# A one-layer mixer and retrieval kernel: first pass in another order, one convolution chunk on GpSimd, the first head's picks in two steps of eight

### What is the reference?

```python
def hybrid_mixer(xn, ...):
    p = xn @ w_in                                  # q, k, v, o, gates, a, g
    h, C1, n1, m1 = mlstm_chunkwise(q, k, v, ...)
    h = h * sigmoid(o)
    u = a * sigmoid(g)
    c = depthwise_conv(concat(buf0, u), w_dw) + b_dw           # 31 taps, 512 channels
    c = silu(group_norm(c, gn_gain, gn_bias))
    return concat(h, c) @ w_out
def peer_ffn(xn, ...):
    sc1, i1 = top_k(q1 @ keys1.T, 16); sc2, i2 = top_k(q2 @ keys2.T, 16)   # per token and head, 8 heads
    top_sc, top_c = top_k(all pair sums of sc1 and sc2, 16)
    experts = i1[top_c // 16] * 128 + i2[top_c % 16]
    z = softmax(top_sc) * gelu(dot(x, u_tab[experts]))
    return sum(z * v_tab[experts])
x = x + hybrid_mixer(rmsnorm(x)); x = x + peer_ffn(rmsnorm(x)); y = rmsnorm(x)
```

### Which lines change?

It changes five things.

1. Order of the first pass. The four v projections come before the four o projections. The statistics of the first two convolution chunks come after all sixteen projections rather than after fifteen; those of the last two come ahead of the last two o projections. `output_first` does all of the recurrent half (k 0 to 3) for both PSUM banks, then the convolution half, where before it did so for the first bank only. ScalarE's sixteen copies of `spread_w` move from behind the gates to behind `silus`, and VectorE takes one of the two copies of the transposed tile 1 that ScalarE made.
2. VectorE convolves chunks 0 and 1 together and then chunk 2 alone; GpSimd convolves chunk 3, as a multiplication and an addition for each tap.
3. The first head of tile 1 is picked in two steps of eight (`first_eight`), with a gather's wait after each.
4. The waits on `picked` and `scores_read` are renumbered for the extra step.
5. The lists that weave the second pass are new.

```diff
-PAIRS = [(0, 1, 16, 0), (1, 1, 8, 16), (2, 1, 5, 24), (3, 1, 4, 29), (4, 1, 3, 33), (5, 3, 2, 36), (8, 8, 1, 42)]
-CAND = 50
+PAIRS = [(0, 1, 0, 16, 0), (1, 1, 0, 8, 16), (2, 1, 0, 5, 24), (3, 1, 0, 4, 29), (4, 1, 0, 3, 33), (5, 3, 0, 2, 36), (8, 8, 0, 1, 42)]
+CAND, FAR = 50, 42
+PAIRS_NEAR = [(0, 1, 0, 8, 0)] + PAIRS[1:-1]
+PAIRS_FAR = [(0, 1, 8, 8, 8)] + PAIRS[-1:]
...
+FIRST_IN = [*range(16), *range(20, 24), *range(16, 20)]
-CONV_RUNS = [(0, 1), (2, 3)]
+RUNS = [slice(0, 2), slice(2, 4)]
+CONV_RUNS = [(0, 1), (2,)]
+POOL_CHUNK = 3
...
-DVE_STEPS = ("r8 d10 r1 d12 r4 d14 g1 d14 r1 d4 r2 d3 r1 d2 r1 d2 r1 d5 r1 d1 r1 g1 d4 r1 d2 r1 d25 g1 d21 r1 d4 "
+DVE_STEPS = ("r8 d15 r1 d5 r4 d16 g1 d14 r1 d4 r1 d1 r1 d2 r1 d2 r1 d6 g1 d3 r1 d3 r1 d1 r1 d6 r1 d4 r1 d16 g1 d19 "
...
@@ GpSimd, ahead of the gathers @@
+            pool.wait_ge(ld_conv, 16 * 4)
+            pool.wait_ge(u_ready, 2)
+            out = cv[0][:, POOL_CHUNK, :]
+            products = [region[:, 2048 + 128 * i:2176 + 128 * i] for i in range(2)]
+            for j in range(TAPS):
+                win = up[:, POOL_CHUNK, j:j + PROMPT_W[0]]
+                if j == 0:
+                    step(pool.tensor_scalar(out, win, wdw[:, POOL_CHUNK, 0:1], bdw[:, POOL_CHUNK:POOL_CHUNK + 1], ALU.mult, ALU.add))
+                    continue
+                if j > 2:
+                    step.done(but=1)
+                step(pool.tensor_scalar(products[j % 2], win, wdw[:, POOL_CHUNK, j:j + 1], None, ALU.mult))
+                step.done()
+                ins = pool.tensor_tensor(out, out, products[j % 2], ALU.add)
+                if j < TAPS - 1:
+                    step(ins)
+            ins.then_inc(conv_pool, 1)
...
-                if (kind, n) == ("u", TOPK):
-                    pool.wait_ge(picked, 2)
+                if kind == "u" and n in (TOPK // 2, TOPK):
+                    pool.wait_ge(picked, n // (TOPK // 2) + 1)
@@ TensorE @@
+            def output_first():
+                pe.wait_ge(att_done, 1)
+                p = [job(("out", 0, i)) for i in range(2)]
+                for ks in (range(0, 4), range(4, 8)):
+                    if ks[0]:
+                        pe.wait_ge(mix_c, CC)
+                    for i in range(2):
+                        for j in range(4):
...
-            project_in(0, 4, 15)
+            project_in(0, 4, 16)
             by_group("mean", "first", 0)
-            project_in(0, 15, 16)
             scores_in_chunk(1)
...
-            project_in(0, 20, 24)
+            project_in(0, 20, 22)
             within_chunk(1)
             by_group("mean", "first", 1)
+            project_in(0, 22, 24)
             by_group("var", "first", 1)
@@ VectorE @@
-            convolutions([{3: lambda: gate_rows(0), 16: lambda: rows_after(0)},
-                          {8: lambda: centre("first", 0), 12: lambda: exponents(1), 18: heads_of_first,
-                           24: lambda: scale("first", 0)}])
-            centre("first", 1)
+            convolutions([{3: lambda: gate_rows(0), 20: lambda: gated(0, RUNS[1]), 26: lambda: rows_after(0)},
+                          {4: lambda: centre("first", 0), 12: lambda: exponents(1), 20: heads_of_first,
+                           28: lambda: scale("first", 0)}])
             evacuated(dve, ("gffn",))
             normalise(1)
+            centre("first", 1)
...
+            def first_eight():
+                s = [score_of(1, c) for c in range(2)]
...
+                near, far = slice(0, 8), slice(8, 16)
+                lists_of(near)
+                pairs(PAIRS_NEAR, q, 2)
+                step.done()
+                yield
+                best_of(near, FAR)
+                experts_at(near, FAR)
+                yield
+                for c in range(2):
+                    step(dve.match_replace(s[c], topv[:, c, near], s[c], LOW))
+                step.done()
+                lists_of(far)
+                pairs(PAIRS_FAR, q, 2)
+                step.done()
+                yield
+                step(dve.match_replace(cand[:, 0, :], best[:, 0, near], cand[:, 0, :], LOW))
+                step.done()
+                best_of(far, CAND)
+                experts_at(far, CAND)
+                yield
```

More of the change, by code:

```diff
@@ L50 @@
 Q_1 = OUT_1 + N_OUT
-UNITS = list(range(N_W)) + list(range(N_IN + N_OUT + 2 * EARLY)) + list(range(N_IN, N_IN + N_OUT)) + \
+FIRST_IN = [*range(16), *range(20, 24), *range(16, 20)]
+UNITS = FIRST_IN + list(range(N_IN, N_W)) + list(range(N_IN + N_OUT + 2 * EARLY)) + list(range(N_IN, N_IN + N_OUT)) + \
         [N_IN + N_OUT + 2 * head + side for head in [*range(EARLY, PH), *range(EARLY)] for side in range(2)]
@@ L58 @@
            [(kind, c) for kind in "kqov" for c in range(H)]
-CONV_RUNS = [(0, 1), (2, 3)]
+KINDS = [[KINDS_IN[i] for i in FIRST_IN], KINDS_IN]
+RUNS = [slice(0, 2), slice(2, 4)]
+CONV_RUNS = [(0, 1), (2,)]
+POOL_CHUNK = 3
 PART = 32
@@ L143, in order_of_banks @@
     jobs += [("gates", 0), ("gffn",)]
[L144 to L147, removed]
+    project(0, 4, 16)
+    jobs += [("mean", "first", 0), ("cols", 1)]
     project(0, 16, 18)
@@ L151, in order_of_banks @@
     jobs.append(("var", "first", 0))
-    project(0, 20, 24)
-    jobs += [("dens", 1), ("mean", "first", 1), ("var", "first", 1), ("hT", 1)]
+    project(0, 20, 22)
+    jobs += [("dens", 1), ("mean", "first", 1)]
+    project(0, 22, 24)
+    jobs += [("var", "first", 1), ("hT", 1)]
     outputs(0)
@@ L428, in build @@
         mix_c, conv_done, conv_s_done, hist_ready = sem("mix_c"), sem("conv_done"), sem("conv_s_done"), sem("hist_ready")
+        conv_pool = sem("conv_pool")
         rows_set, rows_exp = sem("rows_set"), sem("rows_exp")
@@ L463, in weight_job @@
             if i < N_IN:
-                return "in", n // N_W, i
+                return "in", n // N_W, n % N_W
             if n < N_W:
@@ L543, in _ @@
             sp.dma_start(o["conv_s"], hist_out).then_inc(out_s, 16)
-            sp.wait_ge(u_ready, 2 * len(CONV_RUNS))
+            sp.wait_ge(u_ready, 2 * len(RUNS))
             sp.dma_start(o["conv_p"], up[:, :, MAX_P:MAX_P + HIST]).then_inc(out_p, 16)
@@ L659, in _ @@
                     parts += 1
-                    pool.wait_ge(picked, parts + 1 if n else 1)
-                if (kind, n) == ("u", TOPK):
-                    pool.wait_ge(picked, 2)
+                    pool.wait_ge(picked, parts + 2 if n else 1)
+                if kind == "u" and n in (TOPK // 2, TOPK):
+                    pool.wait_ge(picked, n // (TOPK // 2) + 1)
                 if kind == "v" and n % PART == 0 and t:
@@ L764, in project_in @@
                     n = g * N_W + i
-                    if KINDS_IN[i][0] == "v":
+                    if KINDS[g][i][0] == "v":
                         by_rows(("in", g, i), n, GROUPS[g])
@@ L778, in by_group @@
                     pe.wait_ge(conv_done, i + 1)
+                    if i:
+                        pe.wait_ge(conv_pool, 1)
                 elif unit == "sample":
@@ L855, in within_chunk @@
                 pe.wait_ge(att_p, MO[t] + 1)
-                for i in range(20, 24):
-                    evacuated(pe, ("in", g, i))
+                for i in range(N_IN):
+                    if KINDS[g][i][0] == "v":
+                        evacuated(pe, ("in", g, i))
                 for h in range(H):
@@ L884, in heads_back @@
                 transposes(("hT", t), rows, lambda h: num[0:rows, h, :], H, 1.0)
[L886 to L893, removed]
-                        keep()
[L895 to L901, removed]
+            def output_first():
[6 more added lines that the diff above has]
+                        for j in range(4):
+                            w = weights(N_IN + 4 * i + j)
+                            for k in ks:
+                                ins = pe.matmul(p[i][:, j * 128:(j + 1) * 128], actT[:, k, 0:128], w[:, k, :],
+                                                start=(j == 0 and k == 0), stop=(k == KC - 1), skip_group_check=True)
+                        if ks[0]:
+                            ins.then_inc(pp_full, 1)
+                        keep()
             def output(j):
@@ L1030, in _ @@
             by_group("var", "first", 0)
-            project_in(0, 20, 24)
+            project_in(0, 20, 22)
             within_chunk(1)
             by_group("mean", "first", 1)
+            project_in(0, 22, 24)
             by_group("var", "first", 1)
             heads_back(1)
-            output_first(0)
-            output_first(1)
+            output_first()
             turned(0, (1,))
@@ L1260, in convolutions @@
             def convolutions(between):
+                gated(0, RUNS[0])
+                dve.wait_ge(ld_conv, 16 * 4)
                 for i, chunks in enumerate(CONV_RUNS):
-                    gated(0, slice(chunks[0], chunks[-1] + 1))
-                    dve.wait_ge(ld_conv, 16 * 4)
                     dve.wait_ge(u_ready, i + 1)
@@ L1266, in convolutions @@
                 step.done()
```

(120 more changed lines are left out.)

### What did one profiled run look like?

How to read it: one execution, slowest core, us unless ns; L and a number is a source line. 1 busy time by engine, 2 the same in 40 slices (tenths; PEclk the granted TensorE clock), 3 DMA queues, 4 the chain that set the end, 5 groups by cost and what they waited for, 6 DMA issues and landing times.

```text
span 1647.9 us, 16595 instructions
## 1 busy us (share of the span) xinstructions
PE 1018.5 (62%) x5557; PEld 525.4 (32%) x5557; DVE 1074.1 (65%) x2727; ACT 279.5 (17%) x668; POOL 1047.9 (64%) x1135
## 2 busy tenths in 40 slices
PE   8898999897877989973333358633333333333344
PEld 8786544375664765540000011100000000000001
DVE  4758888658494685877857675757676767545420
ACT  4334263321310431211000000000000000000000
POOL 2006456665456664667777777777777777777772
PEclk9999999998788989985555678866555567665577
DMA  6769999999998999999999999999999999999996
GB/s 210 259 209 410 373 401 415 380 412 368 410 367 319 408 409 414 418 413 407 416 419 419 419 417 420 419 420 419 420 419 419 420 419 419 419 420 419 420 419 247
DMA packets 178652, 643.92 MB, mean 391 GB/s; under 512 B 21728, under 2 KB 21736, under 8 KB 178440
## 3 DMA queue, kind: packets, MB, share of 16 engines
q0 software_dynamic: 156672, 570.49, 85.7%
q1 hardware_dynamic: 21320, 70.28, 11.4%
q10 hardware_dynamic: 576, 2.10, 0.3%
HBM read 637.24 MB, written 5.16 MB: 390 GB/s over the span
## 4 chain that ended last, share of the span: by engine, by line
PE 30%; POOL 29%; DMA 19%; issue 11%; DVE 8%; ACT 3%; POOLq 0%; ACTq 0%; DVEq 0%
POOL ring L679 15%; PE pp L719 13%; DMA ring<-in_u_experts,expert_idx 8%; POOL w_ring L679 4%; PE pp L729 4%; PE y L1008 4%; DMA ring<-in_v_experts,expert_idx_by_token 4%; POOL C_sample L679 3%; POOL act_T L679 3%; DVE ring L1192 2%; POOL keys_T L679 2%; DMA C_sample<-in_u_experts,expert_idx 2%; DMA act_T<-in_v_experts,expert_idx_by_token 1%; PE pp L898 1%; DMA w_ring<-in_u_experts,expert_idx 1%
## 5 line engine op out<-in xcount | busy, mean ns | idle before, releaser
L1192 DVE SCALAR_TENSOR_TENSOR ring<-ring,x_normed 128x1024 f32<-128x1024 f32 x371 | 444.9, 1218 | 214.2 <-DMA ring<-in_u_experts,expert_idx 211.7
L679 POOL DMA_INDIRECT ring<-in_u_experts,expert_idx x371 | 354.6, 956 | 228.1 <-issue 90.0
L679 POOL DMA_INDIRECT ring<-in_v_experts,expert_idx_by_token x353 | 338.4, 959 | 154.1 <-issue 99.0
L719 PE MATMUL pp<-act_T,w_ring 128*128 128x128 f32 (+2 forms) x1280 | 285.9, 384 | 15.5 <-ACT act_T L1777 8.1
L1008 PE MATMUL a<-ring,z_columns 128*32 128x512 f32 x632 | 212.9, 945 | 65.2 <-DMA ring<-in_v_experts,expert_idx_by_token 38.1
L719 PEld LDWEIGHTS pp<-act_T,w_ring 128*128 128x128 f32 x1280 | 197.2, 200 | 102.5 <-issue 95.5
L1008 PE MATMUL y<-ring,z_columns 128*32 128x512 f32 x848 | 208.7, 777 | 32.2 <-DMA ring<-in_v_experts,expert_idx_by_token 26.8
L1008 PE MATMUL a<-w_ring,z_columns 128*32 128x512 f32 x148 | 87.0, 1028 | 86.1 <-DMA w_ring<-in_v_experts,expert_idx_by_token 39.2
L1008 PE MATMUL a<-act_T,z_columns 128*32 128x512 f32 x64 | 53.1, 1041 | 83.0 <-DMA ring<-in_v_experts,expert_idx_by_token 40.9
L1008 PE MATMUL a<-keys_T,z_columns 128*32 128x512 f32 x60 | 52.0, 1022 | 84.0 <-DMA ring<-in_v_experts,expert_idx_by_token 38.5
L729 PE MATMUL pp<-w_ring,act_T 128*128 128x128 f32 (+1 forms) x832 | 99.7, 279 | 5.8 <-DVE x_res L1497 3.0
(11 more groups left out here) (323 smaller groups left out, 1700.7 us busy)
## 6 DMA issues: line engine op xcount, KB each, us to landing
w_ring<-in_w_all SPq DMA_DIRECT2D x104, 512.0 KB, 6.6
ring<-in_u_experts,expert_idx POOLq DMA_INDIRECT x371, 10.2
ring<-in_v_experts,expert_idx_by_token POOLq DMA_INDIRECT x353, 9.4
ring<-in_w_all SPq DMA_DIRECT2D x8, 512.0 KB, 9.0
x_res<-in_x_prompt SPq DMA_DIRECT2D x4, 512.0 KB, 15.8
C_sample<-in_state_C SPq DMA_DIRECT2D x4, 512.0 KB, 13.2
out_C_s<-C_sample ACTq DMA_DIRECT2D x4, 512.0 KB, 9.7
out_y_p<-x_res SPq DMA_DIRECT2D x16, 128.0 KB, 5.1
```

The costliest lines, as they stand in the source:

```text
L679: pool.indirect_dma_start(out=slot[s], out_offset=None, in_=a["u_experts"] if kind == "u" else a["v_experts"], in_offset=bass.IndirectOffs ...
L719: ins = pe.matmul(p[:, lo:width], w[:, k, :], actT[:, k, lo:width], start=(k == 0), stop=(k == KC - 1))
L1192: dve.scalar_tensor_tensor(out=slot[s], in0=slot[s], scalar=1.0, in1=xn_now[:, :], op0=ALU.mult, op1=ALU.mult, accum_out=dots[:, part % 4, ...
```

### What were the times without the change?

| what | value |
|---|---|
| time, median of 3 runs | 1649.8 us (1640.27 to 1652.99) |
| the profiled execution's own time | 1649.62 us |
| span of that execution | 1647.9 us |
| DMA engines busy, 123 to 1620 us | 1.01 of the stretch, 409 GB/s |
| DMA engines busy, 0 to 41 and 41 to 82 us | 0.64 and 0.71, 209 and 257 GB/s |
| bytes moved, whole span | 643.92 MB, of which the gathers' queue 570.49 MB |
| VectorE, one convolution tap of one chunk (128x128), with both chunks in turn | 340 ns in the record; 30 of them in a row take 7.94 us |
| VectorE, each of the three 128x800 steps from positions to expert numbers | 0.99 us |
| GpSimd, copy of 128x960 | 0.99 us |
| GpSimd, one gather instruction, and the step from one to the next | 0.94 us, 1.24 us |

### What did the forecast say?

The DMA engines were taken to bound the kernel from about 123 us, with the first pass's path through TensorE and VectorE ahead of that. Sum: 1649.8 - 10.5 (first pass) - 3 (lists) = 1636 us, range 1620 to 1651.

### What happened to the run time?

The kernel needs nearly the same time, 0.38% more.

The change made the kernel slightly slower: 1653.36 us (1648.55 to 1657.6) against 1646.16 us (1640.27 to 1654.0), 42 runs of each, ratio 1.0038 with a 95% interval of 1.0029 to 1.0047. That is 7.2 us more by these medians and 6 us by the ratio, where 1636 us was forecast, 14 us less than the 1649.8 us of the three runs known then.

What follows compares the result with a forecast made beforehand.

Steps and rivals of the forecast that it cites:

- the new weaving lists: Second pass: the new order of interleaved work may add or take some 5 us; 3 us counted as won.
- the convolution chunk on GpSimd: First pass: 61 GpSimd operations at 0.3 to 0.5 us each, in about 35 us from 30 to 66 us; no delay.
- The rest of the change: First pass: 9 us from the earlier output projection plus 1.5 us of the 4 us from quicker picks, 10.5 us won.
- strongest rival: GpSimd's dependent operations cost about 1 us each or slow VectorE; last statistics 25 us late, 1664 us; no own chance given.
- Its other half: The rival's alternative, in the first pass: GpSimd's convolution operations slow VectorE on a shared resource; no separate size given.
- The first gather: Start of the second pass's gathers, at 119.89 us before: comes 13 us earlier.
- The output projection: End of the first pass, on TensorE: starts some 9 us earlier than 82.57 us, as waits and copies leave its path.
- The picks: VectorE, first scores to first picks: eight picks instead of sixteen take 5 us instead of 9.1, 4 less.
- the gap between the picks' last cast and the first gather: Between the first picks and the first gather at 119.89 us: the 4.2 us should stay.
- What the head start is worth: DMA before the gathers: key and query weights still load in 4 us, only idle share 0.38 won; 10.5 us in all.
- That the end moves only with the start of the gathers and with how evenly they are fed: Second pass: from about 123 us the sixteen DMA engines have no idle time, share 1.01, so only these two matter.

### Why was the prediction wrong?

**The main cause: the new weaving lists.** The prediction counted them as 3 us won, give or take 5, in a sum that came to 1636 us. The change with only its lists put back took 1638.6 us against 1653.4 us with them, so they cost 14.7 us; put into the kernel before with nothing else, they took it from 1646.1 to 1657.8 us. With the old lists the change is a gain of 7.5 us (ratio 0.9951, interval 0.9928 to 0.9975). This is the step that failed: I had no row for the lists, and gave the term a size and a sign by guess, although they set which engine frees which buffer when.

A second term failed with it: the convolution chunk on GpSimd, counted as no delay, cost 6.5 to 6.8 us. The rest of the change, counted as 10.5 us won, won 14.9 us (1647.0 to 1632.1 us with the old lists and all convolution on VectorE). As measured, the terms give 14.7 + 6.5 - 14.9 = 6.3 us lost, which is about what the whole change lost.

**The mechanism.** VectorE and TensorE run in a fixed order. The new lists place fewer dot products and fewer sums ahead of many steps of the second pass. Then an engine can come to such a step early and stand there for another engine, with the work that frees buffers still behind it. In the changed kernel VectorE came at 223.6 us to a step that needs TensorE's first convolution of the second pass, with 64 dot products done, and stood 7.8 us; GpSimd meanwhile stood 9.9 us for a buffer. With the old lists VectorE did four more dot products first, came at 234.8 us and didn't stand. From 125 to 600 us VectorE waited 79 us for TensorE with the new lists and 49 us with the old ones (61 us in the kernel before). GpSimd waited 143 us for dot products, sums and picks, with the old lists 133 us. The DMA engines moved 378 GB/s in that stretch, with the old lists 389:

```profile
125.00:600.00 475.00, 417.46 (x2628) 268.18 (x2627) 335.59 (x849) 142.77 (x333) 267.60 (x279) 0.92 0.97 378
125.00:600.00 475.00, 420.00 (x2640) 275.50 (x2638) 349.21 (x872) 151.50 (x357) 278.01 (x288) 0.92 0.98 389
```

475 us x 11 GB/s is 5.2 MB, ten gathers, or 12 us at the 418 GB/s that both kernels move from 600 to 1600 us. That is most of the 14.7 us. That the lists cost it is shown by the runs; that waits of this kind make up the whole of it is not, as one was followed, worth 7 us. Nor is it shown which of the lists costs how much: with VectorE's old lists and TensorE's and ScalarE's new ones the kernel took 1687.6 us, more than with either set.

**GpSimd's convolution chunk: the mechanism was named, but as the unlikely case.** The prediction's 0.3 to 0.5 us for each of 61 operations, and no delay, came from one long copy. In these rows, the first and typical later ones, a tap is two dependent operations:

```profile
30.29 3.40 POOL L665 TENSOR_SCALAR region<-C_sample,w_dw,b_dw 128x128 f32<-128x128 f32 x1 [18.42 <-DVE C_sample L1283]
...
35.69 3.15 POOL L671 TENSOR_TENSOR region<-region 128x128 f32<-128x128 f32 x1
...
41.24 0.60 POOL L669 TENSOR_SCALAR region<-C_sample,w_dw 128x128 f32<-128x128 f32 x1
41.92 0.45 POOL L671 TENSOR_TENSOR region<-region 128x128 f32<-128x128 f32 x1
42.35 0.60 POOL L669 TENSOR_SCALAR region<-C_sample,w_dw 128x128 f32<-128x128 f32 x1
```

A tap is mostly 1.1 to 1.3 us from multiplication to multiplication (two of the operations took over 3 us each), and the chunk ran from 30.3 to 71.6 us, 41 us where 35 were there. The row that shows the price is VectorE's wait at the end of its own runs:

```profile
58.77 1.32 DVE L1237 SCALAR_TENSOR_TENSOR region<-C_sample,w_dw,region 128x128 f32<-128x128 f32 x3
71.68 0.22 DVE L1295 COPY C_sample<-C_sample 128x120 f32<-128x120 f32 x1 [11.59 <-POOL region L671]
```

With that chunk on VectorE instead, the output projection started 10.2 us earlier, and the kernel took 6.8 us less with the new lists and 6.5 us less with the old. The prediction's strongest rival, dependent operations of about 1 us each that hold the last statistics up, had this path with 25 us late in place of 10. Its other half, that GpSimd slows VectorE, shows little: 12 taps of two chunks took 3.22 us on VectorE with GpSimd at work and without, and of eight taps of one chunk from 44.0 us on most took 0.35 us each and none over 0.43 us. But VectorE was spared little. It does a tap in 0.27 us with two chunks in turn; with one chunk alone each tap waits for the one before it, and a tap takes 0.40 to 0.41 us. First the change, then the kernel with the chunk back on VectorE:

```profile
48.19 3.21 DVE L1237 SCALAR_TENSOR_TENSOR region<-C_sample,w_dw,region 128x128 f32<-128x128 f32 x8
48.56 4.28 DVE L1217 SCALAR_TENSOR_TENSOR region<-C_sample,w_dw,region 128x128 f32<-128x128 f32 x16
```

So VectorE's second run, without the fourth chunk, ended only 1.9 us earlier (60.1 against 61.9 us). The Trainium skill, "GPSIMD Engine Reference", section 3.1, puts a two-input elementwise add on GpSimd at about 2.6 cycles per element, against about one on VectorE, besides the dispatch of each instruction. This trace agrees in direction: the 128-column addition mostly took 0.45 to 0.59 us on GpSimd, more than the 0.27 us of a whole fused tap on VectorE.

**The first gather: nearly the forecast number, by luck.** It came 11.8 us earlier, 13 were forecast, but by other terms. The output projection started 2.7 us earlier, not 9, because of GpSimd's chunk (with it on VectorE 12.9 us). It was 1.5 us shorter, which was not counted. The picks gained 9.1 - 4.8 = 4.3 us, forecast 4. And 3.3 us came from the gap between the picks' last cast and the first gather, 4.2 us before and 0.9 us after, which was expected to stay.

**What the head start is worth.** I took 10.5 us for 13 us of earlier gathers, since weights still load. With the old lists 12.3 us at the first gather were 4.9 us at gather 56 of 1088 and 8.0 us at the last, and 7.5 us in time. With all convolution on VectorE and the old lists, 19.0 us at the first gather gave 14.9 us. So a part of the head start is lost, two fifths in the first kernel and a fifth in the second, where a fifth was counted. That the weights are the reason isn't shown: with the old lists the head start shrank from 14.0 to 4.9 us between gathers 11 and 30, where GpSimd waited longer for dot products. From 100 to 176 us, first the kernel before, then the change with the old lists:

```profile
POOL ring L679 <- DVE ring L1192: 6.2, 4, 3.9
POOL ring L704 <- DVE ring L1219: 17.4, 11, 5.8
```

**What held.** That the end moves only with the start of the gathers and with how evenly they are fed: from about gather 400 on all kernels keep the same pace, and each profiled execution's offset there is its gain or loss at the end within 3 us (the change 5.5 and 4.7 us, with the old lists -7.4 and -9.9 us).

### What carries over to other kernels?

Where several engines in fixed program order share a ring of buffers, time the lists that interleave their work as a set, in the old kernel as well as the new, before anything is put down to the change that came with them. If a head start at the front of a saturated stage is lost, look for an engine that stands for another with work that frees buffers still behind it. Price an operation that moves to another engine by a row of the same shape on that engine, with its dependent chain, not by the rate of one long copy; and take what the relieved engine gains from a row of what it keeps, done alone.

### What did the runs show that was not expected?

Lists that don't belong together cost more than either set: 1687.6 us with VectorE's old lists and TensorE's and ScalarE's new ones, 1693.8 us with only VectorE's points put back, against 1638.6 us for all old and 1653.4 us for all new.

The gap between the last cast of the first picks and the first gather was 4.2 and 4.4 us in the kernel before and in that with the new lists alone, 4.0 us in the two kernels with all of the convolution on VectorE, but 0.9 us in the four kernels in which GpSimd had convolved a chunk (the change as it was, with all old lists, with VectorE's old ones, and with VectorE's old points). What GpSimd does in these 3 us no run shows. It means that GpSimd's chunk gave back 3.1 of the 10.2 us that it cost the output projection.

Two of GpSimd's first operations on the chunk took 3.40 and 3.15 us, where the others of the same shape took 0.45 to 0.73 us. They ran from 30.29 to 33.69 and from 35.69 to 38.84 us. VectorE's two last stretches of taps of two chunks in turn lie beside them, and each operation ended less than 0.5 us after its stretch:

```profile
30.02 3.22 DVE L1237 SCALAR_TENSOR_TENSOR region<-C_sample,w_dw,region 128x128 f32<-128x128 f32 x12
35.83 2.69 DVE L1237 SCALAR_TENSOR_TENSOR region<-C_sample,w_dw,region 128x128 f32<-128x128 f32 x10
```

All four kernels with a chunk on GpSimd have the same pair of long operations beside the same two stretches. So it looks as if VectorE's taps held GpSimd up, for some 5 of the 6 us by which the chunk overran its 35 us; no run moved them apart to test that.
